# Routing logits of the last tile taken from the residual rows with folded router weights, in a two-layer diffusion step with mixture of experts

## The chip, the core and the metric

The kernel runs on 1 core of one Trainium2 chip. The metric is device time in microseconds (us), lower is better. A core has TensorE (PE; matmuls and transposes), VectorE (DVE), ScalarE (ACT), GpSimd (POOL) and SyncE (SP), which run their own instruction streams and meet at semaphores, and 16 DMA engines.

## The reference

Two groups of tokens, 128 context rows and 256 latent rows of width 1024, pass through two layers that share one set of weights. What matters here is the end of the first half of a layer and the router:

```
x = LN_affine(alpha * x + gate1 * (concat(A, B, C) @ W_out))     # LN(.) * ln1_g + ln1_b
h = LN(x) * (1 + scale2) + shift2
scores = sigmoid(h @ w_router)                                   # 16 experts in 4 groups
gates: best group by (scores + b_router), its best two experts, weights normalised
x = LN_affine(alpha * x + gate2 * MoE(h))
```

A, B and C are neighbourhood attention, a gated convolution and differential attention. shift1, scale1, gate1, shift2, scale2 and gate2 come from the condition vector (one for context, one for latents) by a matmul. LN is a plain normalisation over the 1024 columns with eps 1e-5. All is float32.

## The kernel before, in words

The 384 rows are three tiles of 128 (tile 0 is context, tiles 1 and 2 are latent); `x` stays in SBUF. A layer runs: input projection (L549, L552), attention in 18 steps with the modulation vectors 2 to 5 computed among them (L503), output projection (`out_proj`, L639: four column groups of 8 matmuls for each tile, 96 in a layer, two records for each float32 matmul), two normalisations and the modulation (VectorE), the router, the routing tables (VectorE, L1496 to L1648), and then the expert blocks, which gather rows of `h2` from DRAM by index and stream the weights of the experts that have tokens. Each engine's order is written out by hand; engines wait on semaphores.

After the projection VectorE takes the tiles in turn. `first_residual` (L1422) multiplies y by gate1 into `wide`, adds alpha * x and takes statistics; `first_gain` (L1453) centres and scales x with ln1's gain and bias and takes statistics again; `modulate` (L1457) centres and scales into `h2` and counts `h2_ready`. Tile 2's residual comes in three parts (`last_residual`, L1431), as its columns get ready, with tile 1's modulation between them. Each centring (L1409) and scaling (L1414) is one pass over 1024 columns. The power that gives 1/std of each set of statistics is taken by GpSimd (L1713).

The router of a tile is: `router_T` (L655), eight transposes of `h2` in two PSUM banks; ScalarE copies them to `hT` (L1099); `router` (L662), eight matmuls of 32 columns of weights into four row groups (L669); ScalarE copies that (L1106); a matmul with `fold` adds up the groups (L675); ScalarE takes exp(-logit) into `rt` (L1111). TensorE and ScalarE do these steps tile by tile. VectorE, after two small copies (L1496, L1497), waits for the logits of all tiles and starts the routing (L1500). In layer 0 TensorE also computes the first two modulation vectors of layer 1, in halves (`first_mods`, L515): the first half ahead of the routers, the second behind them. Behind the routers, when VectorE's mask is ready, L886 and L889 place the tokens.

PSUM slots are A, B, C (two banks each), D and E (one each). `psum_plan` lists which product uses which slot in which turn; `claim` waits for the slot's last reader. GpSimd's queue issues its DMAs in order: gate_b (L1762, gate1 broadcast) when the modulation rows have been stored to DRAM (`mod_rows`), mod2_b (L1765) when attention has ended. `h2` rows go to DRAM from SP's queue (L419). At the start GpSimd loads the router's constants (L1728 to L1730) before it takes the roots for tiles 1 and 2 (L1703).

## Time and profile before

| | us |
|---|---|
| median of 3 timed runs (lowest to highest) | 929.68 (929.44 to 930.47) |
| the profiled execution | 925.57 |
| its span, from the first to the last instruction | 923.9 |
| TensorE busy in the span | 738.1 (80%) |
| VectorE busy | 318.3 (34%) |
| ScalarE busy | 216.4 (23%) |
| GpSimd busy | 110.3 (12%) |

Busy time is an average over stages with different limits. What a change in one stage is worth is read from the chain of waits in that stage: it goes back from the last instruction, at each step to what released it, or to the instruction before it on the same engine. In a timeline a row is one or more like instructions on an engine; the bracket at the end is how long the engine had been idle before, and what released it. L numbers are lines of the kernel; a line can be that of a helper used in several places (L487 for all transposes, L1409 and L1414 for all centrings and scalings).

### The profile page before, as it was taken

To read this page: it belongs to the slowest core of one execution; us is meant where nothing else is said; L and a number is where in the kernel's file an instruction comes from. 1 tells how busy PE (TensorE), PEld (TensorE's weight loads), DVE (VectorE), ACT (ScalarE), POOL (GpSimd) and SP (SyncE) were. 2 spreads that over 40 slices of the span, in tenths; PEclk is the share of its full clock that TensorE was granted. 3 is DMA by queue.
4 is the path that set the end of the run, shared out by engine and by line. 5 is a ranking of instruction groups with operands and counts; after the bars stand their busy time and mean duration, and the time that the engine had idled before them with its cause. 6 is when DMAs were issued, how large, how long until landed. Compare 5 with 4: busy or idle time off the path is not lost.

```text
span 923.9 us, 13456 instructions
## 1 busy us (share of the span) xinstructions
PE 738.1 (80%) x4038; PEld 467.3 (51%) x4039; DVE 318.3 (34%) x757; ACT 216.4 (23%) x508; POOL 110.3 (12%) x162
## 2 busy tenths in 40 slices
PE   4899999877983799999149999987799349899810
PEld 1685565545862454545038655555488225445400
DVE  0203203553597300010282221245628761000137
ACT  0421011554011122322124001055500112122310
POOL 0420100000001111113243000000000111011030
PEclk9899999999997799999759999999999669999955
DMA  9992496597066998796492423329421389952141
GB/s 375 407 311 112 155 400 233 208 382 313 8 228 251 383 419 310 270 428 230 150 365 105 177 91 110 130 78 390 194 92 46 121 358 418 424 198 98 47 160 68
DMA packets 38036, 213.45 MB, mean 231 GB/s; under 512 B 7025, under 2 KB 7617, under 8 KB 21073
## 3 DMA queue, kind: packets, MB, share of 16 engines
q1 hardware_dynamic: 19152, 157.39, 43.0%
q0 software_dynamic: 12352, 40.99, 12.2%
q10 hardware_dynamic: 6464, 14.23, 4.3%
q8 instruction: 35, 0.57, 0.2%
q14 instruction: 33, 0.26, 0.1%
HBM read 194.70 MB, written 27.33 MB: 240 GB/s over the span
## 4 chain that ended last, share of the span: by engine, by line
PE 67%; DVE 13%; issue 7%; DMA 6%; ACT 2%; POOL 2%; ACTq 1%; SPq 0%; DVEq 0%; POOLq 0%
PE psum L552 20%; PE psum L705 8%; PE psum L549 7%; PE psum L639 6%; PE psum L714 6%; PE psum L731 4%; PE psum L503 3%; PE psum L742 3%; PE psum L684 3%; PE psum L487 3%; DMA big<-in_weights 2%; DMA v_sb<-h_rows,gcol 1%; POOL shared L1836 1%; PE psum L571 1%; DVE stats L1220 1%
## 5 line engine op out<-in xcount | busy, mean ns | idle before, releaser
L552 PE MATMUL psum<-big 128*128 128x384 f32 x576 | 186.8, 486 | 0.0
L552 PEld LDWEIGHTS psum<-big 128*128 128x128 f32 x576 | 109.1, 190 | 74.8
L1656 DVE SCALAR_TENSOR_TENSOR shared<-shared,psum 128x256 f32<-128x256 f32 x28 | 11.8, 421 | 227.5 <-ACT shared L1141 227.5
L639 PE MATMUL psum<-big 128*128 128x256 f32 x384 | 83.4, 379 | 1.6 <-ACT big L1070 1.6
L639 PEld LDWEIGHTS psum<-big 128*128 128x128 f32 x384 | 72.8, 190 | 11.8 <-issue 2.0
L714 PE MATMUL psum<-big,shared 128*64 128x256 f32 x576 | 74.4, 416 | 3.8 <-ACT shared L1130 2.2
L705 PE MATMUL psum<-big,shared 128*128 128x512 f32 x160 | 72.3, 606 | 0.7 <-issue 0.4
L549 PE MATMUL psum<-big 128*128 128x256 f32 x288 | 66.4, 392 | 1.2 <-ACT big L953 1.2
L549 PEld LDWEIGHTS psum<-big 128*128 128x128 f32 x288 | 56.3, 197 | 10.0 <-ACT big L953 2.0
L714 PEld LDWEIGHTS psum<-big,shared 128*64 128x64 f32 x576 | 45.9, 150 | 27.9 <-issue 9.9
L487 PE MATMUL psum<-const,big 128*128 128x128 f32 x104 | 20.0, 316 | 40.9 <-ACT big L946 28.7
L705 PEld LDWEIGHTS psum<-big,shared 128*128 128x128 f32 x160 | 30.2, 194 | 36.1 <-issue 36.1
L1356 DVE TENSOR_REDUCE mxs<-psum 128x2 f32<-128x768 f32 (+1 forms) x36 | 28.0, 778 | 41.3 <-PE psum L571 40.5
L487 PEld LDWEIGHTS psum<-const,big 128*128 128x128 f32 x104 | 13.9, 172 | 53.8 <-issue 32.5
L742 PE MATMUL psum<-big,shared 128*64 128x512 f32 x144 | 36.0, 620 | 4.2 <-ACT shared L1154 4.2
L976 ACT ACTIVATE shared<-psum 128x384 f32<-128x384 f32 x24 | 11.8, 492 | 110.8 <-PE psum L552 110.8
L1034 ACT ACTIVATE big<-psum,mxs 128x384 f32<-128x384 f32 (+1 forms) x72 | 35.9, 506 | 7.5 <-PE psum L487 2.8
L1316 DVE TENSOR_TENSOR wide<-shared,const 128x256 f32<-128x256 f32 x16 | 6.8, 425 | 87.2 <-ACT shared L974 60.4
L731 PE MATMUL psum<-big,shared 128*128 128x512 f32 x80 | 36.0, 592 | 0.0
L515 PE MATMUL psum<-big,condT 128*32 128x256 f32 x256 | 19.9, 459 | 17.3 <-DMA big<-in_weights 8.2
L1141 ACT ACTIVATE shared<-psum 128x256 f32<-128x256 f32 x28 | 10.8, 384 | 97.1 <-PE psum L705 51.8
L1136 ACT ACTIVATE shared<-psum 128x1024 f32<-128x1024 f32 x26 | 26.6, 1025 | 18.8 <-PE psum L684 18.8
(262 smaller groups left out, 850.6 us busy)
## 6 DMA issues: line engine op xcount, KB each, us to landing
big<-in_weights SPq DMA_DIRECT2D x80, 1024.0 KB, 7.1
big<-in_experts SPq DMA_DIRECT2D x22, 2048.0 KB, 14.6
big<-in_experts SPq DMA_DIRECT2D x22, 1024.0 KB, 11.5
moe_rows<-ln_b POOLq DMA_DIRECT2D x3, 3584.0 KB, 26.7
moe_rows<-shared ACTq DMA_DIRECT2D x10, 512.0 KB, 3.1
moe_rows<-shared ACTq DMA_DIRECT2D x36, 128.0 KB, 7.0
ln_b<-in_ln POOLq DMA_DIRECT2D x4, 1024.0 KB, 7.8
gate_b<-mod_rows POOLq DMA_DIRECT2D x4, 1024.0 KB, 7.6
```

Of the source, the lines that this page charges most:

```text
L487: ins = pe.transpose(out[:, k * P:(k + 1) * P], src(k), ident)
L503: ins = pe.matmul(out[32 * g:32 * g + 32, :], condT[:, k, :], w[n][:, k, :], start=(k == 0), stop=(k == KC - 1), skip_group_check=True)
L549: ins = pe.matmul(bank(name)[:, 0:256], hT[:, k, part * P:(part + 1) * P], w[piece][:, k, :], start=(k == 0), stop=(k == KC - 1))
L552: ins = pe.matmul(bank(name)[:, 0:T], w[piece][:, k, part * P:(part + 1) * P], hT[:, k, :], start=(k == 0), stop=(k == KC - 1))
L639: ins = pe.matmul(out, mix[:, k, t * P:(t + 1) * P], w[:, k, :], start=(k == 0), stop=(k == KC - 1), skip_group_check=True)
L684: ins = pe.transpose(psA[:, k * P:(k + 1) * P], xg[b].rearrange("p (a k) -> p a k", k=KC)[:, :, k], ident)
L705: ins = pe.matmul(psD, xT[:, k * P:(k + 1) * P], w[:, 2 * DE * k:2 * DE * k + 2 * DE], start=(k == 0), stop=(k == KC - 1))
L714: ins = pe.matmul(psD[HALF * j:HALF * j + HALF, 0:DE], xT[:, k * P:k * P + HALF], w[:, 2 * DE * k + DE * j:2 * DE * k + DE * j + DE], star ...
L731: ins = pe.matmul(psC[:, 512 * n:512 * n + 512], hidT[:, k * P:(k + 1) * P], w[:, UP + D * k + 512 * n:UP + D * k + 512 * n + 512], start= ...
L742: ins = pe.matmul(psC[HALF * n:HALF * n + HALF, 0:512], hidT[:, HALF * k:HALF * k + HALF], w[:, UP + D * k + 512 * n:UP + D * k + 512 * n ...
L1034: ins = act.activation(probs[:, i % 3, m, 0:nk], src, ACT.Exp, bias=mxs[:, i % 3, m:m + 1], accum_out=rsum[:, i % 3, m:m + 1])
L1356: ins = dve.tensor_reduce(mxs[:, i % 3, :], bank(name, 2)[:, :, 0:nk], AX.X, ALU.max, negate=True)
```

## The change

For tile 2 the logits are no longer computed from h but from the residual rows r = alpha * x + gate1 * y. With mean m1 and root r1 of the first normalisation, and m2, r2 of the second, the router's sum over h is linear in r, so the gain of ln1 and (1 + scale2) are multiplied into the router's weights, and the means are taken out by subtracting a row from the weights ("centred" weights). What is left is logits = r2 * (r1 * (r @ W') - b') + shift row, where W', b' and the shift row do not depend on the rows.

- GpSimd loads ln1's gain and bias as columns once for both layers at the start (`ln_col`, two DMAs), and in each layer shift2 and 1 + scale2 of the latents as columns (`mod_col`, in runs of 8 floats) ahead of gate_b.
- VectorE forms four products of the router's weights with these columns and reduces them, after its last attention step and ahead of the wait for gate1. TensorE sums them over the partitions with a matmul of ones (`sums`), placed in `out_proj` behind the second column group of tile 0. VectorE turns the sums into `folded_w`, `fold_b` and the rest.
- After the last part of tile 2's residual VectorE signals `x_last`, and TensorE transposes x itself. VectorE goes on with both normalisations and the modulation of tile 2, which the experts still need; its first pass writes to `wide`, and x is overwritten only after the transposes. Before the last scaling it applies the two roots to tile 2's logits, and ScalarE takes their exponential.
- TensorE does all transposes, then all three routers, then the three folds. Both halves of `first_mods` come behind them. ScalarE's copies are grouped in the same way; `logitT` has a buffer for each tile.

```
@@ -147,10 +147,11 @@
     jobs += [(("y", t), "ABC"[t]) for t in range(TILES)]
+    jobs.append(("sums", "E"))
     jobs.append(("ylast", "D"))
     for t in range(TILES):
-        jobs += [(("h2T", t, 0), "ABC"[2 * t % 3]), (("h2T", t, 1), "ABC"[(2 * t + 1) % 3]),
-                 (("logitT", t), "E"), (("logit", t), "E")]
+        jobs += [(("h2T", t, 0), "ABC"[2 * t % 3]), (("h2T", t, 1), "ABC"[(2 * t + 1) % 3])]
+    jobs += [(("logitT", t), "EDA"[t]) for t in range(TILES)] + [(("logit", t), "EDE"[t]) for t in range(TILES)]
     jobs.append(("place", "E"))
@@ -211,13 +212,15 @@
         condT = sb("condT", [P, KC, 32])
+        mod_col = sb("mod_col", [P, 2, KC])
+        ln_col = sb("ln_col", [P, DEPTH, 2, KC])
         kout = cache[:, 0:768]
         conds = head[:, 528:560].rearrange("p (a c k) -> p a c k", a=2, c=2)
-        logitT = head[:, 640:768]
+        logitT = head[:, 384:768].rearrange("p (t n) -> p t n", t=TILES)
         mrow1 = head[:, 0:512].rearrange("p (v n) -> p v n", v=2)
@@ -267,6 +270,13 @@
         yo = [shared[:, 4096 + D * b:4096 + D * b + D] for b in range(3)]
+        folded_w = shared[:, 4096:4096 + KC * E + E]
+        fold_terms = shared[:, 4352:4864].rearrange("p (n k e) -> p n k e", n=4, k=KC)
+        fold_part = shared[:, 4864:4864 + 4 * E + 2]
+        ones_f = shared[:, 4992:5120]
+        fold_sum = shared[:, 5120:5120 + 4 * E + 2]
+        fold_u, fold_v, fold_b, last_logit = (shared[:, 5200 + E * n:5200 + E * n + E] for n in range(4))
+        fold_tmp = shared[:, 5376:5376 + KC * E].rearrange("p (k e) -> p k e", k=KC)
         fetched = [shared[:, 1024 * i:1024 * i + 1024] for i in range(6)]
@@ -298,6 +308,8 @@
         logitT_ready = sem("logitT_ready")
+        mod_col_in, fold_parts, fold_ready = sem("mod_col_in"), sem("fold_parts"), sem("fold_ready")
+        x_last, last_logit_ready, last_exp = sem("x_last"), sem("last_logit_ready"), sem("last_exp")
         mask_ready, sel_ready, sidx_ready = sem("mask_ready"), sem("sel_ready"), sem("sidx_ready")
@@ -640,6 +652,10 @@
                             release_with(ins)
+                    if t == 0 and n == 1:
+                        pe.wait_ge(fold_parts, L + 1)
+                        claim(pe, L, "sums")
+                        produced(pe.matmul(bank("sums")[:, 0:4 * E + 2], ones_f, fold_part, start=True, stop=True), "sums")
                     if t == 2 and n == 1:
@@ -653,26 +669,36 @@
             def router_T(L, t):
-                pe.wait_ge(h2_ready, 3 * L + t + 1)
+                src = x if t == 2 else h2
+                if t == 2:
+                    pe.wait_ge(x_last, L + 1)
+                else:
+                    pe.wait_ge(h2_ready, 3 * L + t + 1)
                 for part in range(2):
                     transposes(("h2T", t, part), KC // 2,
-                               lambda k: h2[:, t, :].rearrange("p (a k) -> p a k", k=KC)[:, :, part * (KC // 2) + k])
+                               lambda k: src[:, t, :].rearrange("p (a k) -> p a k", k=KC)[:, :, part * (KC // 2) + k])
             def router(L, t):
+                w = folded_w if t == 2 else routw
+                if t == 2:
+                    pe.wait_ge(fold_ready, L + 1)
                 claim(pe, L, ("logitT", t))
                         k = part * 4 + g
-                        ins = pe.matmul(bank(("logitT", t))[32 * g:32 * g + 32, 0:P], routw[:, k * E:k * E + 2 * E],
+                        ins = pe.matmul(bank(("logitT", t))[32 * g:32 * g + 32, 0:P], w[:, k * E:k * E + 2 * E],
                                         hT[:, k, t * P:(t + 1) * P], start=(part == 0), stop=(part == 1),
                 produced(ins, ("logitT", t))
+            def logits(L, t):
                 pe.wait_ge(logitT_ready, 3 * L + t + 1)
                 claim(pe, L, ("logit", t))
-                produced(pe.matmul(bank(("logit", t))[:, 0:E], logitT, fold[:, :], start=True, stop=True), ("logit", t))
+                produced(pe.matmul(bank(("logit", t))[:, 0:E], logitT[:, t, :], fold[:, :], start=True, stop=True),
+                         ("logit", t))
             def tokens_T(i):
@@ -865,17 +891,19 @@
                     out_proj(L, t)
+                router_T(L, 0)
+                router_T(L, 1)
+                router_T(L, 2)
+                pe.wait_ge(constb_ready, 7)
+                router(L, 0)
+                router(L, 1)
+                router(L, 2)
+                logits(L, 0)
+                logits(L, 1)
+                logits(L, 2)
                 with pe.If(L < DEPTH - 1):
                     first_mods(lambda j: item(L, NEXT0 + j), 0)
-                router_T(L, 0)
-                pe.wait_ge(constb_ready, 7)
-                router(L, 0)
-                router_T(L, 1)
-                router(L, 1)
-                router_T(L, 2)
-                router(L, 2)
-                with pe.If(L < DEPTH - 1):
                     first_mods(lambda j: item(L, NEXT0 + j), 1)
@@ -1099,23 +1127,28 @@
                                                 bank(name).rearrange("p (b q) -> p b q", q=P), copy), name)
-                def logit_exps(t):
+                def logitT_out(t):
                     name = ("logitT", t)
                     await_product(act, L, name)
-                    act.activation(logitT, bank(name)[:, 0:P], copy).then_inc(logitT_ready, 1)
+                    act.activation(logitT[:, t, :], bank(name)[:, 0:P], copy).then_inc(logitT_ready, 1)
                     act.wait_ge(logitT_ready, 3 * L + t + 1)
                     act.sem_inc(free[plan[name][0]], 1)
+                def logit_exps(t):
                     name = ("logit", t)
                     read_out(act.activation(rt[:, 0, t * E:(t + 1) * E], bank(name)[:, 0:E], ACT.Exp, scale=-1.0), name)
-                h2T_out(0)
+                for t in range(TILES):
+                    h2T_out(t)
+                for t in range(TILES):
+                    logitT_out(t)
                 logit_exps(0)
-                h2T_out(1)
                 logit_exps(1)
-                h2T_out(2)
-                logit_exps(2)
+                act.wait_ge(last_logit_ready, L + 1)
+                act.activation(rt[:, 0, 2 * E:3 * E], last_logit, ACT.Exp, scale=-1.0).then_inc(last_exp, 1)
                 with act.If(L < DEPTH - 1):
@@ -1289,7 +1322,7 @@
                 pre_stats(t, 0)
-            dve.wait_ge(router_in_s, 48)
+            dve.wait_ge(router_in_s, 80)
             dve.tensor_copy(constb[:, 0:P], wide[:, 0:P]).then_inc(constb_ready, 1)
@@ -1401,6 +1434,39 @@
                     link(ins)
+                route_w = routw[:, 0:KC * E].rearrange("p (k e) -> p k e", k=KC)
+                norm_col = ln_col[:, bass.ds(L, 1), :, :].rearrange("p u v k -> p (u v) k")
+                def over_experts(col):
+                    return col.rearrange("p (k u) -> p k u", u=1).broadcast_to([P, KC, E])
+                def over_chunks(row):
+                    return row.rearrange("p (u e) -> p u e", u=1).broadcast_to([P, KC, E])
+                dve.wait_ge(mod_col_in, 16 * (L + 1))
+                link(tt(fold_terms[:, 0, :, :], route_w, over_experts(mod_col[:, 1, :]), ALU.mult))
+                link(tt(fold_terms[:, 1, :, :], fold_terms[:, 0, :, :], over_experts(norm_col[:, 0, :]), ALU.mult))
+                link(tt(fold_terms[:, 2, :, :], fold_terms[:, 0, :, :], over_experts(norm_col[:, 1, :]), ALU.mult))
+                link(tt(fold_terms[:, 3, :, :], route_w, over_experts(mod_col[:, 0, :]), ALU.mult))
+                link(dve.tensor_reduce(fold_part[:, 0:4 * E].rearrange("p (n e) -> p n e", n=4),
+                                       fold_terms.rearrange("p n k e -> p n e k"), AX.X, ALU.add))
+                link(dve.tensor_reduce(fold_part[:, 4 * E:4 * E + 2], norm_col, AX.X, ALU.add))
+                link(dve.memset(folded_w[:, KC * E:KC * E + E], 0.0))
+                dve.memset(ones_f, 1.0).then_inc(fold_parts, 1)
+                await_product(dve, L, "sums")
+                read_out(dve.tensor_copy(fold_sum, bank("sums")[:, 0:4 * E + 2]), "sums")
+                await_read(dve, L, "sums")
+                link(ts(fold_u, fold_sum[:, 0:E], 1.0 / D, None, ALU.mult))
+                link(stt(fold_v, fold_u, fold_sum[:, 4 * E:4 * E + 1], fold_sum[:, E:2 * E], ALU.mult, ALU.subtract))
+                link(ts(fold_v, fold_v, 1.0 / D, None, ALU.mult))
+                link(stt(fold_b, fold_u, fold_sum[:, 4 * E + 1:4 * E + 2], fold_sum[:, 2 * E:3 * E], ALU.mult, ALU.subtract))
+                link(tt(fold_tmp, over_experts(norm_col[:, 0, :]), over_chunks(fold_u), ALU.mult))
+                link(tt(fold_tmp, fold_terms[:, 1, :, :], fold_tmp, ALU.subtract))
+                tt(folded_w[:, 0:KC * E].rearrange("p (k e) -> p k e", k=KC), fold_tmp, over_chunks(fold_v), ALU.add)\
+                    .then_inc(fold_ready, 1)
                 dve.wait_ge(gate1_in, 16 * (L + 1))
@@ -1444,6 +1510,8 @@
                     link(stt(x[:, t, c], x[:, t, c], ALPHA, wide[:, c], ALU.mult, ALU.add))
+                    if part == 2:
+                        dve.sem_inc(x_last, 1)
                     thirds = stats[:, 1:3, :, :].rearrange("p a b s -> p (a b) s")
@@ -1469,8 +1537,21 @@
                 last_residual(2)
-                first_gain(2)
-                modulate(2)
+                centred(2, 7, wide[:, 0:D], ln_b[:, 0, :])
+                dve.wait_ge(rstd_ready, 9 * L + 5)
+                await_product(dve, L, ("h2T", 2, 1))
+                link(stt(x[:, 2, :], wide[:, 0:D], lnv[:, 1, 1:2], ln_b[:, 1, :], ALU.mult, ALU.add))
+                dve.sem_inc(gained, 1)
+                norm_stats(L, 8, x[:, 2, :])
+                centred(2, 8, h2[:, 2, :], mod2_b[:, 1, 1, :])
+                await_product(dve, L, ("logit", 2))
+                read_out(stt(last_logit, bank(("logit", 2))[:, 0:E], lnv[:, 1, 1:2], fold_b, ALU.mult, ALU.subtract),
+                         ("logit", 2))
+                await_read(dve, L, ("logit", 2))
+                dve.wait_ge(rstd_ready, 9 * L + 6)
+                stt(last_logit, last_logit, lnv[:, 2, 1:2], fold_sum[:, 3 * E:4 * E], ALU.mult, ALU.add)\
+                    .then_inc(last_logit_ready, 1)
+                scaled(L, 8, h2[:, 2, :], mod2_b[:, 1, 0, :]).then_inc(h2_ready, 1)
                 def v16(n):
@@ -1495,8 +1576,9 @@
                 dve.tensor_copy(from_block[:, 0:1], tab[:, T_FIRST:T_FIRST + 1]).then_inc(from_ready, 1)
-                for t in range(TILES):
+                for t in range(2):
                     await_read(dve, L, ("logit", t))
+                dve.wait_ge(last_exp, L + 1)
                 link(ts(v16(1), v16(0), 1.0, None, ALU.add))
@@ -1728,6 +1810,9 @@
             pool.dma_start(broute[:, :], brouter_in.partition_broadcast(P)).then_inc(router_in_s, 16)
+            for l in range(DEPTH):
+                pool.dma_start(ln_col[:, l, :, :], ln_in[l, 0:2, :].rearrange("v (p k) -> p v k", k=KC))\
+                    .then_inc(router_in_s, 16)
             for t in (1, 2):
@@ -1759,6 +1844,7 @@
                 stop_here(pool, "pool")
+                pool.dma_start(mod_col[:, :, :], mod_d[1, 1:3, :].rearrange("v (p k) -> p v k", k=KC)).then_inc(mod_col_in, 16)
                 pool.dma_start(gate_b[:, :, :], mod_d[:, 0, :].partition_broadcast(P)).then_inc(gate1_in, 16)
```

## Rows read from the trace of the kernel before

**Rows 1.** Chain of waits, layer 0: start us, us, engine tile line, instructions.

```profile
224.64 27.88 PE psum L639 x128
...
252.54 1.24 DVE wide L1425
...
268.20 3.66 PE psum L515 x64
...
281.20 0.20 DVE rt L1500
...
301.32 9.15 DMA v_sb<-h_rows,gidx
```

**Rows 2.** Chain of waits, layer 1, from the last modulation to the routing.

```profile
722.86 1.29 DVE shared L1414
...
724.20 1.99 PE psum L487 x8
...
728.84 0.20 DVE rt L1500
```

**Rows 3.** Timeline, VectorE, layer 0, tile 2: start, us, engine line op, tiles, [idle].

```profile
268.11 0.42 DVE L1446 SCALAR_TENSOR_TENSOR x<-x,wide 128x256 f32<-128x256 f32 x1
...
270.83 1.28 DVE L1414 SCALAR_TENSOR_TENSOR x<-x,lnv,ln_b 128x1024 f32<-128x1024 f32 x1
...
275.50 1.28 DVE L1414 SCALAR_TENSOR_TENSOR shared<-shared,lnv,big 128x1024 f32<-128x1024 f32 x1
...
276.88 0.15 DVE L1497 CAST from_block<-tab 128x1 uint32<-128x1 f32 x1
```

**Rows 4.** Timeline, layer 0, from the end of attention to the first residual.

```profile
216.90 0.80 POOL L1762 DMA_DIRECT2D gate_b<-mod_rows  x1 [9.18 <-DMA mod_rows<-mrow]
...
220.64 0.42 DVE L1375 TENSOR_SCALAR big<-big,rinv 128x384 f32<-128x384 f32 x1
...
224.64 41.68 PE L639 MATMUL psum<-big 128*128 128x256 f32 x192 [0.78 <-ACT big L1070]
...
238.73 1.22 DVE L1425 TENSOR_TENSOR wide<-psum,gate_b 128x1024 f32<-128x1024 f32 x1 [17.66 <-PE psum L639]
```

**Rows 5.** Timeline, VectorE, small instructions of the routing in layer 0.

```profile
290.88 0.16 DVE L1567 TENSOR_SCALAR gidx<-psum 128x1 uint32<-128x1 f32 x1 [0.20 <-PE psum L905]
...
291.19 0.43 DVE L1570 TENSOR_TENSOR wide<-const,rt 128x256 f32<-128x256 f32 x1 [0.15 <-DVE gidx L1567]
...
294.98 0.29 DVE L1591 TENSOR_TENSOR wide<-st,const 128x132 f32<-128x132 f32 x1
...
307.23 0.52 DVE L1645 TENSOR_REDUCE wide<-wide 128x22 f32<-128x352 f32 x1
```

**Rows 6.** Timeline, TensorE and ScalarE, layer 1, transposes and routers.

```profile
714.36 1.15 PE L487 MATMUL psum<-const,shared 128*128 128x128 f32 x8 [0.67 <-DVE shared L1414]
...
715.10 1.09 ACT L1099 ACTIVATE big<-psum 128x512 f32<-128x512 f32 x2 [43.33 <-PE psum L487]
...
718.83 0.82 PE L669 MATMUL psum<-big,routw 128*32 128x128 f32 x16 [0.33 <-ACT big L1099]
...
720.12 0.39 PE L675 MATMUL psum<-fold,head 128*128 128x16 f32 x2 [0.47 <-ACTq L1108]
...
724.20 1.97 PE L487 MATMUL psum<-const,shared 128*128 128x128 f32 x8 [3.69 <-DVE shared L1414]
```

**Rows 7.** Timeline, TensorE, layer 0, the placing matmuls.

```profile
286.80 0.31 PE L886 MATMUL psum<-maskb,constb 128*128 128x16 bf16 x6 [2.26 <-DVE maskb L1512]
```

**Rows 8.** Instructions and transfers that touch mod_rows, both layers.

```profile
DMA to landing us min/median/max: 5.8/7.6/9.8
```

**Rows 9.** DMA issues: out<-in engine op xcount, KB each, median us to landing.

```profile
moe_rows<-ln_b POOLq DMA_DIRECT2D x3, 3584.0 KB, 26.7
...
convp<-in_conv POOLq DMA_DIRECT2D x2, 4.0 KB, 6.5
```

**Rows 10.** Timeline, GpSimd, at the start of the program.

```profile
35.62 0.19 POOL L1703 TENSOR_TENSOR lnv<-mv,half 128x1 f32<-128x1 f32 x1 [2.75 <-DVE mv L1236]
```

## The prediction, made before the changed kernel had run

> **What bounds the kernel now.** I read the chain of waits first, around the end of each layer's output projection, because the change lies there. In layer 0 the chain runs on TensorE (L639), passes to VectorE at 252.54 when tile 1's y is full, and reaches L1500, the first instruction of the routing, at 281.20 [rows 1]. Its last stop before the routing is not VectorE: the first half of the next layer's modulation (L515, 3.66 us at 268.20) delays the transposes of tiles 0 and 1, and the three tiles then go through TensorE and ScalarE one behind the other. In layer 1 there is no such half; VectorE itself is last, its modulation of tile 2 starts at 722.86, and then come transposes (1.99 us), copies, router, fold and exponential, until L1500 starts at 728.84 [rows 2]. After L1500 everything hangs on the routing: the gathers of token rows (the first on the chain, 9.15 us from 301.32) start from its indices [rows 1]. So what counts is when L1500 starts. Second I read the timeline of VectorE for the last tile [rows 3] and its idle time before the first y [rows 4].
>
> **What goes.** Tile 2's modulated rows are finished 1.28 us after 275.50, at 276.78 [rows 3]; L1500 starts 4.42 us later [rows 1]. In layer 1 they are finished at 722.86 + 1.28 = 724.14, and L1500 comes 4.70 us later [rows 2, 3]. In the changed kernel the transposes of tile 2 take x as soon as the residual is written, at 268.11 + 0.42 = 268.53, which is 447.36 later, 715.89, in layer 1 (275.50 to 722.86 gives the shift) [rows 2, 3]. The logits then need no finished tile 2, only its two variances, and all of TensorE's and ScalarE's part can lie beside VectorE's normalisation.
>
> **What VectorE gets on the path.** The normalisations themselves stay: two centrings, two scalings, the statistics, as many passes of 1.28 us as before, one of them into another buffer. New are one semaphore instruction after the residual (0.04, an estimate: a fifth of a small instruction) and two instructions on 128x16 before the last scaling. The first reads PSUM and must be seen before the second: L1567, a like read, starts 0.31 before the next one [rows 5]. The second I take at 0.2, near the 0.18 that lie between the small instructions here. Together 0.55. Then the last scaling, and behind it L1496 and L1497, which used to lie in the wait: from the start of the scaling to that of L1497 are 276.88 - 275.50 = 1.38, and 0.22 more to L1500, so 1.60 [rows 3]. ScalarE's exponential of the last logits has those 1.60 to run in. L1500 thus starts at 275.50 + 0.55 + 1.60 = 277.65 in layer 0 and at 725.01 in layer 1: 3.55 and 3.83 earlier, 7.38 together. With the added instructions at nothing it would be at most 4.42 + 4.70 = 9.12.
>
> **Does TensorE keep up?** In layer 1 its transposes start at 714.36 and take 1.15 a tile; ScalarE's copies are 1.09 a tile from 715.10; a router is 0.82 [rows 6]. Grouped: 24 transposes end at 714.36 + 3.45 = 717.8 (x is there at 715.89), VectorE overwrites x at 270.83 + 447.36 = 718.19 [rows 3], 0.4 later. Copies end at 718.4, three routers at 717.8 + 2.5 = 720.3, the copy and the fold of three tiles some 1.4 later (one fold matmul is 0.39 [rows 6]; the slot of tile 0 must be read before tile 2's), 721.7. VectorE asks for tile 2's logits at 722.9: 1.2 to spare, so I cost this at nothing. In layer 0 the projection ends at 224.64 + 41.68 = 266.3 [rows 4], and by the same steps the logits are done 8 later, at 274.3. Both halves of L515 now come behind them, 2 x 3.66 [rows 1], until 281.7; the placing matmuls (L886) started 5.6 after L1500 [rows 7], so are due near 283.3. That wait hides the halves; without it, what is left of them would stand before L886.
>
> **The folding itself.** VectorE adds 9 instructions before the sums and 8 behind them. Before: four products of 128 elements at 0.29 (the 132-element L1591), a reduction of 512 at about 0.7 (L1645 takes 0.52 for 352), four small ones: some 2.5 us. Behind: a copy, four small ones, three products, some 2.2 [rows 5]. VectorE is free at 220.64 + 0.42 = 221.06 and idles 17.66 until 238.73 [rows 4]; both parts fit. TensorE starts the projection at 224.64 with 192 records in 41.68, 0.217 each, and meets the wait for the parts behind 32 of them, at 231.6 [rows 4]; the second part then ends near 234.3, before 238.73. What does not hide is the matmul of the sums: it stands in the projection, and tile 1's y, which the chain waits for, comes that much later. Nearest rows: a pair of 0.39 with 16 columns, alone, and 0.43 for a pair of 256 columns in the stream [rows 4, 6]. With its wait I take 0.3, bounds 0.1 and 0.6: 0.6 in two layers.
>
> The Trainium skill, VectorE: DVE Perf Modes, Rules for kernel authors, says of chained operations to minimise their number, since each pays its flush. By it the 17 instructions, 4.7 us by the rows, would be a bad trade for 3.7 saved if they stood on the path, and the sum would be 2 x (4.7 - 3.7) + 0.6 = 2.6 us slower; the trace shows 17.66 us of idle time where they stand.
>
> **Transfers.** POOL issues the read of two modulation rows as columns ahead of gate_b, at 216.90; its issue is at most 0.8 as that of gate_b, and gate_b, landing 9.8 later at the most [rows 4, 8], is in long before 238.73. The columns come in runs of 32 bytes; convp, in runs as short, landed in 6.5 [rows 9], reads of these rows in 5.8 to 9.8 [rows 8]: 224.2 to 227.5. With 2.5 of work the parts are ready by 230.0 against 231.6. No stall; it begins with a landing at 229.1, 11.4 after an issue that ends at 217.7. The two column loads at the start cost POOL two issues where it idled 2.75 before L1703 [rows 10]: nothing; uncovered 1.6, at gate_b's 0.8 each.
>
> **Sum.** 7.38 - 0.6 = 6.8 us off the profiled 925.57: 918.8. The timed median of 929.68 is 4.1 above that execution; the difference carries over: 922.9. Bounds: 9.1 - 0.2 = 8.9 (920.8) and 6.8 - 0.6 - 1.6 = 4.6 (925.1).
>
> **Rivals.** (a) VectorE waits for tile 2's logits: tile 2's transposes in layer 1 took 1.97 for 8 where tile 0's took 1.15 [rows 6]. If the grouped work ran like that, three tiles' transposes would be 2.5 later and routers 1.8, less 1.2 to spare: 3.1 a layer. In one layer: gain 3.7, 926.0; in both nearly nothing. For it: TensorE had been idle for 3.69 before the slow ones, and in the new order it waits too, for copies and for x. Against: these waits are short, and tile 0's transposes, which followed the projection after 0.67, took 1.15 [rows 6]. (b) The gain is given back behind the routing: the gather of 9.15 us ends the wait there [rows 1], and if the row stores or the expert loads set its end, an earlier index buys nothing: 929.7. Against: tile 2's rows are ready at most 1 us later than now, near 277.7, some 20 us before the second gather, and the expert loads are themselves issued from the routing's results, so they move with it. (c) Slower: the columns land late. Everything hangs on one wait in the middle of the projection. A stall of 3.4 a layer eats the gain, that is a landing 14.8 after the issue. The longest landing of POOL's loads and stores is 26.7, for 3.5 MB [rows 9]; at a landing of twice the 9.8, the stall is 8.2 a layer, and the time 922.9 + 16.4 = 939.3. For it: weights are streaming then, and 256 short runs are the worst shape in the kernel. Against: of the reads of these rows none took over 9.8 [rows 8], and the short runs 6.5 [rows 9].
>
> On (c), the Trainium skill, DMA: Bandwidth & Descriptors, Bandwidth, calls transfers under 64 KB descriptor-dominated, which speaks against so small a read; its fixed cost of about 2.0 us would put the landing (an estimate from that page) near 220, and the 4 KB row of 6.5 is longer, so the row decides.
>
> **How the numbers follow.** Forecast 0.70; (a) 0.14; (b) 0.09; (c) 0.07. The range is 920.8, the bound of the costs, to 926.8, which takes in (a) in one layer. What a measurement of this kernel can tell from no change is 0.2%, 1.9 us: faster holds the forecast and nearly all of (a), 0.83; same (b) and (a) in both layers, 0.10; slower (c), 0.07.
>
> **What would show it.** L1500 should start about 1.6 behind the start of tile 2's last scaling, and VectorE's wait of over 4 us for the logits should be gone; L1425 of tile 1 should start about 0.3 later after TensorE's start of the projection; TensorE's records of L639 should show one gap of at most 0.6, not several us; tile 2's eight transposes should take about 1.15. Wrong it is if VectorE idles before the first instruction on the last logits, or if the span from L1500 to the first expert block grows.

## The result and the profile after

The changed kernel took 918.56 us, median of 4 runs (915.99 to 925.6), against 929.56 (927.4 to 930.47) for the kernel before: 0.9899 of its time, 95% interval 0.9862 to 0.9936. The forecast was 922.9, its range 920.8 to 926.8. Faster was right; the time lies 2.2 us under the range.

The profiled execution took 920.87 us, its span 919.2. The page's first line and its row of busy times (us, share of the span, instructions):

```profile
span 919.2 us, 13497 instructions
PE 736.9 (80%) x4042; PEld 469.1 (51%) x4043; DVE 328.0 (36%) x793; ACT 215.7 (23%) x508; POOL 114.9 (13%) x166
```

VectorE is busy for 328.0 us where it was for 318.3: it does 9.7 us more work in a shorter time.

Line numbers have moved: the projection L639 is now L651, the first y's L1425 is L1491, the scaling L1414 is L1480, the transposes L487 are L499, the router L669 is L692, the logits' fold L675 is L700, the modulation L515 is L527, and the routing begins at L1582 instead of L1500. The chain of waits of the changed kernel, layer 0 and then layer 1 (start us, us, engine tile line, instructions), answers to [rows 1, 2]:

```profile
227.44 7.14 PE psum L651 x32
...
234.76 20.79 PE psum L651 x96
255.57 1.24 DVE wide L1491
...
279.41 1.20 DVE shared L1480
281.09 0.46 DVE rt L1583
...
300.98 8.87 DMA v_sb<-h_rows,gidx
...
669.68 7.14 PE psum L651 x32
...
697.81 1.24 DVE wide L1491
...
721.64 1.20 DVE shared L1480
723.33 0.46 DVE rt L1583
```

In both layers VectorE now holds the chain from tile 1's y to the routing, without a stop at transposes, copies or a router. The timeline of the changed kernel, layer 0 (start us, us, engine line op, tiles, [idle before]), answers to [rows 3, 4, 6]:

```profile
224.12 0.29 DVE L1449 TENSOR_TENSOR shared<-routw,mod_col 128x128 f32<-128x128 f32 x1 [1.04 <-DMA mod_col<-mod_rows]
...
227.11 0.17 DVE L1457 MEMSET shared<- 128x128 f32 x1
...
234.42 0.33 PE L658 MATMUL psum<-shared 128*128 128x66 f32 x2
...
236.67 0.29 DVE L1467 TENSOR_TENSOR shared<-shared 128x128 f32<-128x128 f32 x1
241.83 1.22 DVE L1491 TENSOR_TENSOR wide<-psum,gate_b 128x1024 f32<-128x1024 f32 x1 [4.87 <-PE psum L651]
...
269.61 2.08 PE L499 MATMUL psum<-const,shared 128*128 128x128 f32 x16 [0.27 <-DVE shared L1480]
...
271.82 1.15 PE L499 MATMUL psum<-const,x 128*128 128x128 f32 x8
...
272.91 1.08 PE L692 MATMUL psum<-big,routw 128*32 128x128 f32 x32
273.81 0.62 PE L692 MATMUL psum<-big,shared 128*32 128x128 f32 x16
...
274.15 1.28 DVE L1543 SCALAR_TENSOR_TENSOR x<-wide,lnv,ln_b 128x1024 f32<-128x1024 f32 x1
...
275.19 0.39 PE L700 MATMUL psum<-fold,head 128*128 128x16 f32 x2 [0.21 <-ACT rt L1142]
...
277.47 1.31 DVE L1475 SCALAR_TENSOR_TENSOR shared<-x,mv,big 128x1024 f32<-128x1024 f32 x1
278.90 0.23 DVE L1548 SCALAR_TENSOR_TENSOR shared<-psum,lnv,shared 128x16 f32<-128x16 f32 x1
279.17 0.23 DVE L1552 SCALAR_TENSOR_TENSOR shared<-shared,lnv 128x16 f32<-128x16 f32 x1
279.32 1.28 DVE L1480 SCALAR_TENSOR_TENSOR shared<-shared,lnv,big 128x1024 f32<-128x1024 f32 x1
...
280.87 0.19 DVE L1582 TENSOR_SCALAR rt<-rt 128x48 f32<-128x48 f32 x1
...
286.14 0.19 DVE L1594 CAST maskb<-rt 128x48 bf16<-128x48 f32 x1
...
278.56 4.95 PE L527 MATMUL psum<-big,condT 128*32 128x256 f32 x85 [0.25 <-issue]
286.46 0.33 PE L914 MATMUL psum<-maskb,constb 128*128 128x16 bf16 x6 [2.95 <-DVE maskb L1594]
```

The routing starts 280.87 - 279.32 = 1.55 behind the start of the last scaling; before it was 281.20 - 275.50 = 5.70 [rows 1, 3], of which VectorE waited 4.17, as the timeline of before shows:

```profile
281.20 0.19 DVE L1500 TENSOR_SCALAR rt<-rt 128x48 f32<-128x48 f32 x1 [4.17 <-ACT rt L1111]
```

After the change L1582 shows no wait. The last logits' two instructions stand just ahead of that scaling, and L1548 shows no idle time before it: TensorE's last fold ended at 275.19 + 0.39 = 275.58, 3.3 earlier. The transposes of x end at 272.97, 1.2 before L1543 overwrites x. The next layer's modulation, L527, ends at 283.51, and TensorE then waits 2.95 for the mask. Near the top, VectorE's partial sums of the folding ("the parts") are ready at 227.28 and TensorE takes them at 234.42; the second part of the folding ends at 236.96, 4.87 of idle time before the first y is there.

Since an execution's length moves by several us of its own, I compare stretches, from first instruction to first instruction. "Work" is the stretch that the change touches, from the first L651 to the routing (L639 to L1500 before). All in us, from one profile each; in the first row, 281.20 - 224.64 = 56.56 [rows 1] and 923.9 - 728.84 = 195.06 [rows 2].

| profile | work, layer 0 | routing to layer 1's projections | work, layer 1 | routing to the end |
|---|---|---|---|---|
| before | 56.56 | 195.33 | 56.84 | 195.06 |
| after | 53.43 | 196.89 | 53.43 | 196.09 |
| grouping alone | 59.08 | 200.91 | 58.82 | 195.49 |
| folding alone | 61.50 | 196.82 | 56.76 | 196.89 |
| columns late | 59.15 | 198.07 | 60.25 | 194.12 |
| after, routing held back | 57.00 | 197.39 | 56.99 | 192.91 |
| last pass off VectorE | 52.42 | 199.12 | 52.41 | 198.02 |

The work is 3.13 and 3.41 shorter, 6.54 together. These two columns repeat: 56.56 and 56.84 in three profiles of before, 53.41 to 53.43 in seven of after and of kernels that differ from it elsewhere. The other columns do not: in unchanged copies, routing to the end is 192.88 to 196.09.

### The profile page after: what moved, and what is told of

Its sections match the earlier page's. It is cut to its first block, busy times and chain, and to the rows that moved or that the text cites. A ratio compares the mean times of both kernels' runs of the same rounds, so it can differ in the third digit from the quotient of the medians.

```text
span 919.2 us, 13497 instructions
## 1 busy us (share of the span) xinstructions
PE 736.9 (80%) x4042; PEld 469.1 (51%) x4043; DVE 328.0 (36%) x793; ACT 215.7 (23%) x508; POOL 114.9 (13%) x166
## 4 chain that ended last, share of the span: by engine, by line
PE 67%; DVE 14%; issue 7%; DMA 6%; POOL 2%; ACT 2%; ACTq 1%; SPq 0%; DVEq 0%; POOLq 0%
PE psum L564 20%; PE psum L731 8%; PE psum L561 7%; PE psum L651 6%; PE psum L740 6%; PE psum L757 4%; PE psum L515 3%; PE psum L768 3%; PE psum L710 3%; DMA big<-in_weights 2%; PE psum L499 2%; DMA v_sb<-h_rows,gcol 1%; POOL shared L1922 1%; DVE stats L1253 1%; PE psum L583 1%
## 5 line engine op out<-in xcount | busy, mean ns | idle before, releaser
L651 PE MATMUL psum<-big 128*128 128x256 f32 x384 | 83.8, 380 | 1.6 <-ACT big L1098 1.6
L651 PEld LDWEIGHTS psum<-big 128*128 128x128 f32 x384 | 72.7, 190 | 11.6 <-issue 2.0
L499 PE MATMUL psum<-const,big 128*128 128x128 f32 x104 | 20.0, 316 | 40.8 <-ACT big L974 28.8
L499 PEld LDWEIGHTS psum<-const,big 128*128 128x128 f32 x104 | 13.9, 173 | 53.5 <-issue 43.9
L527 PE MATMUL psum<-big,condT 128*32 128x256 f32 x256 | 20.4, 460 | 15.7 <-DMA big<-in_weights 8.0
L1795 POOL TENSOR_TENSOR lnv<-lnv,half 128x1 f32<-128x1 f32 x18 | 16.4, 913 | 121.7 <-DVE lnv L1260 106.6
```

The costliest lines, as they stand in the source:

```text
L499: ins = pe.transpose(out[:, k * P:(k + 1) * P], src(k), ident)
L651: ins = pe.matmul(out, mix[:, k, t * P:(t + 1) * P], w[:, k, :], start=(k == 0), stop=(k == KC - 1), skip_group_check=True)
```

## Experiments

**Unchanged copies**, to learn what a measurement of this kernel is worth.

> The kernel before, unchanged, timed against itself. Theory A (the change earns about 6.5 us between the start of the output projection and the start of the routing, in two layers; the rest of the measured 11.0 is the moment at which TensorE's clock comes up early in the program and at the start of layer 1, which differs from execution to execution): the runs spread over 3 to 8 us, median difference within 2 us of zero. Theory B (the change itself earns 4 us more somewhere else): runs of the kernel before lie close together, within 3 us, as the first four did (927.4 to 930.5).

> The changed kernel, unchanged, in more runs. Theory A: median 5 to 8 us under the kernel before in the same job, runs spread over 5 to 10 us, and in the profile the stretch from the first L651 to L1582 is again 53.4 us in both layers (56.6 and 56.8 before). Theory B: 10 to 12 us under it, with something besides those two stretches shorter by 4 us in the profile.

The copy of before: 927.48, median of 12, ratio 1.0013 (0.9997 to 1.003). The copy of after: 917.62, median of 6, ratio 0.9899 (0.9869 to 0.993). The gain repeats: 9.5 between the medians measured together, between the ranges of the two theories. So does the spread: copies of after ran from 912.77 to 921.53. Another copy of after ran later:

> The changed kernel a third time, for the size of the part that the two stretches don't explain: they gave 3.13 + 3.41 = 6.54 us in each of its two profiles, the medians 9.4 and 11.0. Theory A (the rest is the draw of when TensorE's clock comes up, the same for both kernels on the average): median over all runs so far comes down towards 6.5 to 8 under the kernel before. Theory B (the changed kernel draws better than the one before in some stage): it stays at 9 to 11, and the profile shows one of the stages between the stretches (first projections, attention, expert blocks) short again.

919.51, median of 6, ratio 0.991 (0.9891 to 0.9929). Over all 18 runs of after that this document has, the gain comes down to 8.1. One source of the spread is seen ahead of the changed stretches. The timelines of a copy of before and, below it, of this copy of after, at the first projections (same columns as above):

```profile
32.26 9.42 PE L549 MATMUL psum<-big 128*128 128x256 f32 x32 [0.61 <-ACT big L953]
```

```profile
32.47 7.17 PE L561 MATMUL psum<-big 128*128 128x256 f32 x32 [0.61 <-ACT big L981]
```

The same 32 records, started within 0.2 of each other, take 9.42 or 7.17. The windows view of the two, of 32 to 34 us and 34 to 36 us, shows why. Each row has the stretch and its length, then busy time and count of TensorE, its weight loads, VectorE, ScalarE and GpSimd, then the granted clock (1.00 is full speed), the DMA share and GB/s:

```profile
32.00:34.00 2.00, 1.74 (x4) 1.48 (x5) 0.00 (x0) 2.00 (x7) 0.87 (x2) 0.50 0.99 406
34.00:36.00 2.00, 2.00 (x6) 1.55 (x6) 1.49 (x3) 0.65 (x2) 0.17 (x1) 0.50 1.05 420
```

```profile
32.00:34.00 2.00, 1.53 (x7) 1.37 (x8) 0.00 (x0) 2.00 (x6) 2.00 (x4) 1.00 1.03 424
34.00:36.00 2.00, 2.00 (x11) 1.77 (x10) 1.50 (x3) 0.86 (x3) 0.57 (x2) 1.00 1.00 403
```

One execution runs them at 1.2 GHz, the other at 2.4. I call this a draw of the clock, since one and the same kernel shows both: before, as profiled, had the fast draw here (7.17), its copy the slow one (9.42); after, as profiled, had the slow one (9.47), this copy of it the fast one. The Trainium skill (TensorE: Matmul & The Clock Gate, Part 1: The HAM clock gate) says that the number of slow matmuls changes from run to run, and that the penalty is under 1% of a typical span. The rows agree: 2.25 of 925 is 0.24%. Here that is a third of what the change saves in its two stretches (6.54).

**Grouping alone**: TensorE and ScalarE in the new order, all three tiles from modulated rows.

```diff
# shortened
-first_mods(..., 0); router_T(L,0); router(L,0); router_T(L,1); ... first_mods(..., 1)
+router_T(L,0); router_T(L,1); router_T(L,2)
+router(L,0); router(L,1); router(L,2); logits(L,0); logits(L,1); logits(L,2)
+first_mods(..., 0); first_mods(..., 1)
```

> Only the grouping: transposes of all tiles, then the three routers, then the folds, both halves of the next layer's first modulation behind them; tile 2's logits still from its modulated rows, no folded weights. By the steps of the prediction the routers of tiles 0 and 1 now stand behind tile 2's transposes, so from the end of the modulation follow 8 transposes, three routers and the folds: about 1 us later than before in layer 0 and about 3 us in layer 1 (at the lower clock): 3 to 5 us slower than before. Rival: the grouping by itself pays, because layer 0 no longer has L515 ahead of the transposes: 1 to 3 us faster.

934.73, median of 6, ratio 1.0093 (1.0063 to 1.0124): slower, by about 8.6, and more than expected. Its timeline in layer 0:

```profile
280.28 1.97 PE L487 MATMUL psum<-const,shared 128*128 128x128 f32 x8 [8.68 <-DVE shared L1420]
...
286.65 0.19 DVE L1506 TENSOR_SCALAR rt<-rt 128x48 f32<-128x48 f32 x1 [6.24 <-ACT rt L1117]
...
291.93 0.19 DVE L1518 CAST maskb<-rt 128x48 bf16<-128x48 f32 x1
...
295.41 0.31 PE L890 MATMUL psum<-maskb,constb 128*128 128x16 bf16 x6 [0.32 <-issue]
295.89 0.23 DVE L1529 COPY rt<-psum 128x64 f32<-128x64 f32 x1 [2.94 <-PE psum L893]
```

TensorE idles 8.68 until tile 2's rows are there, its transposes then take 1.97, and VectorE waits 6.24 for the logits. What I had left out is the modulation: it now begins behind the logits and ends after the mask (291.93 + 0.19), so that the placing matmuls L890 come right behind it and VectorE waits 2.94 for them. With the work 2.52 and 1.98 longer, that accounts for 7.4 of the 8.6. In the changed kernel the modulation ends 2.8 before the mask (283.51 against 286.33). This is the loss that the prediction named for the case that the cover is gone.

**Folding alone**: the new logits in the old per-tile order, the first modulation half ahead.

```diff
# shortened, against the changed kernel
-router_T(L,0); router_T(L,1); router_T(L,2); router(L,0); ...; first_mods(..., 0)
+first_mods(..., 0); router_T(L,0); router(L,0); logits(L,0); router_T(L,1); ...
```

> Only the folding: tile 2's logits from x with folded weights, but TensorE's and ScalarE's order as before, tile by tile, with the first half of the modulation ahead of the routers. VectorE may overwrite x only behind tile 2's transposes, which now stand behind the routers of tiles 0 and 1: in layer 0 they end near 278.8 where VectorE is ready at 270.8 (8 us of waiting, L1500 about 4.5 later than before), in layer 1 near 721.7 against 718.2 (L1500 about 0.3 earlier). Sum with the matmul of the sums: 4 to 6 us slower than before. Rival: the folding is what pays and the order hardly matters: 4 to 7 us faster.

931.83, median of 12, ratio 1.004 (1.0009 to 1.007): slower, by about 3.7 (0.8 to 6.5 by the interval) where 4 to 6 was expected. Its timeline in layer 0:

```profile
278.09 1.12 PE L499 MATMUL psum<-const,x 128*128 128x128 f32 x8
...
279.36 1.29 DVE L1538 SCALAR_TENSOR_TENSOR x<-wide,lnv,ln_b 128x1024 f32<-128x1024 f32 x1 [8.16 <-PE psum L499]
```

VectorE must not overwrite x until it has been transposed, and these transposes stand last in the old order: 8.16 of idle time. The work is 4.94 longer in layer 0, and in layer 1, where no modulation half is ahead, 0.08 shorter. So neither half pays: grouping removes the wait that folding brings, folding the wait that grouping brings.

**Columns late**, rival (c): the read of the two rows moved behind the last of the modulation loads.

```diff
-pool.dma_start(mod_col, ...)   # ahead of gate_b
...
+pool.dma_start(mod_col, ...)   # behind mod2_b
```

> The changed kernel with the read of the modulation columns issued behind gate_b and mod2_b instead of ahead of them. It prices rival (c) of the prediction. In the profile of the changed kernel mod2_b is issued at 227.25; the columns would be issued at 228 and land 4.7 to 9.8 later, 3.2 us of folding follow, and TensorE would wait for the parts from 234.4 to 236 to 242: 2 to 8 us a layer in the middle of the output projection, all of it on the chain: 4 to 15 us slower than the changed kernel. If the wait had slack that the prediction did not see: no difference.

934.04, median of 8, ratio 1.0054 (1.0033 to 1.0075): slower than before by 5, than the copy of after measured with it (919.51) by 14.5. Its timeline in layer 0:

```profile
227.23 0.72 POOL L1851 DMA_DIRECT2D mod_col<-mod_rows  x1
...
234.38 0.29 DVE L1449 TENSOR_TENSOR shared<-routw,mod_col 128x128 f32<-128x128 f32 x1 [11.29 <-DMA mod_col<-mod_rows]
...
237.58 0.44 PE L658 MATMUL psum<-shared 128*128 128x66 f32 x2 [3.76 <-DVE shared L1457]
```

The columns are used 7.15 after their issue began, and TensorE stands for 3.76 before the sums. The windows view of the same kernel (columns as above), of the 4 us behind the stall and the 4 after them:

```profile
238.00:242.00 4.00, 4.00 (x13) 3.21 (x12) 1.92 (x8) 0.00 (x0) 0.00 (x0) 0.57 0.00 0
242.00:246.00 4.00, 4.00 (x20) 3.54 (x19) 0.00 (x0) 0.00 (x0) 0.00 (x0) 1.00 0.02 4
```

TensorE is busy in all of both, but gets through 13 records in the first at a granted clock of 0.57 and through 20 in the second at 1.00: of the 5.72 that the work is longer than in the changed kernel, about 2 are not the stall itself; the slow records behind it stand there. In the same windows of the changed kernel the clock is 1.00 throughout, with 20 and 21 records. Rival (c) was a real danger with a price above its stall, and in the change it has 7.1 us of room.

**TensorE kept busy**, to remove the slow draw at the start: extra matmuls without use before the first projections and, in the first two, before layer 1.

```diff
# shortened
-first_mods(first_item, 0)
-first_mods(first_item, 1)
+first_mods(first_item, 0, 2)     # two extra matmuls behind the weight items
+first_mods(first_item, 1, 2)
+busy(1, ...)                     # before and behind first_mods_T
...
+busy(8, ident, const[:, 0:512])  # ahead of layer 1, not in the third kernel
```

> The kernel before, with matmuls on constants into a free PSUM bank while TensorE waits: between the weight arrivals at the start, and for about 10 us ahead of layer 1's first transposes. They should keep TensorE at its full clock into the first projections. Theory A: the first-projection stages (32.95 to 35.45 us in layer 0 and 34.45 to 36.00 in layer 1 from profile to profile) become 31 to 33 in both, so 3 to 6 us off, and the spread of the runs gets smaller. If the clock has nothing to do with the spread: no change, or slower by what the added matmuls delay.

> The same two additions in the changed kernel. Theory A: 6 to 8 us under the warm kernel of before, that is 10 to 13 under the kernel before. Theory B (the change itself earns 9 to 11): 9 to 11 under the warm one of before, if what it earns lies elsewhere than in the first projections; if it lies in the first projections, 6.5 under it. In the profile both first-projection stages are 31 to 33.

> The changed kernel with filler matmuls between the weight arrivals at the start alone (without those ahead of layer 1, which stood 3 us in the way of layer 1's transposes in the profile of the warm kernels). Theory A: input projection of the keys and queries (L564's first) always starts near 65.3 us, where it starts at 65.2 to 65.4 or at 67.5 to 67.8 in the profiles so far, so up to 2.4 us off in those executions that drew the low clock and nothing in the others: 0.5 to 2 us faster than the changed kernel on the average. Rival: the fillers cost as much as they bring, no change.

Before with them: 928.08, median of 12, ratio 1.0009 (0.9991 to 1.0028). After with them: 921.47, median of 6, 0.9921 (0.99 to 0.9942). After with those of the start only: 922.12, median of 12, 0.9948 (0.9927 to 0.9968). The first 32 records did take 7.17 in all three profiles. None was faster than what it was made from. Routing to layer 1's projections became 199.15 and 200.07. The timeline of after with both additions shows that this was lost in the expert blocks, ahead of the eight added matmuls (L539):

```profile
398.81 8.80 PE L737 MATMUL psum<-big,shared 128*128 128x512 f32 x16 [0.18 <-issue]
...
447.34 3.63 PE L774 MATMUL psum<-big,shared 128*64 128x512 f32 x8 [2.14 <-ACT shared L1200]
...
468.37 8.56 PE L539 MATMUL psum<-const 128*128 128x512 f32 x16 [17.39 <-DVE lnv L1273]
478.68 1.16 PE L499 MATMUL psum<-const,big 128*128 128x128 f32 x8 [1.75 <-ACT big L987]
```

Two groups of 16 records took 8.80 here and 7.11 in the changed kernel as profiled, and the last eight took 3.63 against 1.94; before with both additions shows one 8.80 and the 3.63. The eight added matmuls did not stand in the way: they ended 1.75 before layer 1's transposes could start, in the other kernel 0.1 before. Why the expert blocks ran slow in these two profiles is not shown. The third kernel has no matmuls added ahead of layer 1 and still was not below the copies of after: its mean is 2.3 above that of the 18 runs, its median level with the two runs of after measured with it (921.55 and 922.7). This is a miss that I can't explain. Its runs spread from 916.8 to 925.4, so the draw at the start is not the only source of the spread.

**Single profiles**, one run each, of before and twice of after, to see whether time is won outside the two stretches.

> The kernel before once more, for its stages. The two stretches 56.6 and 56.8 again; what differs between the executions lies in the first projections, the attention and the expert blocks. If the changed kernel draws better on the average (theory B), the sum outside the two stretches is above the 811.2 to 812.9 that the changed kernel showed; theory A: within 810 to 813 as well.

> The changed kernel once more, for its stages: the two stretches at 53.4 each, the rest of the span 809 to 813. A first matmul group of layer 1's expert blocks after the long gather (16 records of 128x512) takes 8.8 or 7.1 us, by where the clock comes up.

> The same: the two stretches at 53.4 each, the rest of the span 809 to 813 in theory A. If the rest is under 809 in this one and the last, theory B gains: something outside the stretches is shorter in the changed kernel.

927.34, 921.55 and 922.7. The rest of the execution was no shorter after: 923.9 - 56.56 - 56.84 = 810.5 in the first profile of before, 811.8 and 812.3 in the others; 812.3 in the first of after, 812.9 and 811.2 in its two copies, 813.1 and 814.2 in these two, a little above the 809 to 813 expected.

**After, with the routing held back**: three chained passes without use on VectorE, so that the routing starts a little later than before.

```diff
 dve.wait_ge(last_exp, L + 1)
+for _ in range(3):
+    link(dve.memset(wide[:, 0:D], 0.0))
```

> The changed kernel with three chained fills of wide (1024 columns, about 1.1 us each by the rate of the smaller fills) on VectorE ahead of the routing's first instruction, in both layers: the stretch from the projection to the routing gets the length that it had before (56.6 and 56.8), and all else stays changed. Theory A (the gain is the two stretches, 6.5 us, and nothing else): the time is that of the kernel before within 1 us. Theory B (the change also earns 1.5 us or more outside them, as the pooled runs, 8.1 us faster with an interval of 6.7 to 9.5, would allow): still 1.5 to 3 us faster than the kernel before.

926.62, median of 12, ratio 0.9984 (0.9962 to 1.0005). The work is 57.00 and 56.99, so 3.57 and 3.56 longer than in the changed kernel, 7.1 together, and the time is 7.2 above the 18 runs of after and its copies (by means and by medians; 5.4 to 9.1 from resampling the runs). Within that interval, what VectorE's chain loses before the routing is lost whole. Against before, the work is 0.6 longer and the time 0.8 shorter by the medians, 1.5 by the ratio, with an interval from 3.5 shorter to 0.5 longer: that all of the gain lies in the two stretches fits, and a small gain elsewhere is not excluded.

**The last pass off VectorE**: tile 2's last scaling done by ScalarE, its addition by GpSimd, to beat both kernels.

```diff
# without the semaphores between the engines
-scaled(L, 8, h2[:, 2, :], mod2_b[:, 1, 0, :])
+act.activation(h2[:, 2, :], h2[:, 2, :], copy, scale=lnv[:, 2, 1:2])
+pool.tensor_tensor(h2[:, 2, :], h2[:, 2, :], mod2_b[:, 1, 0, :], ALU.add)
```

> The changed kernel with tile 2's last scaling taken off VectorE: ScalarE multiplies by the root behind the last exponential, GpSimd adds the shift. The routing then starts about 1.1 us earlier (0.35 instead of 1.47 behind the second instruction on the last logits) in each layer: stretches of 52.3 instead of 53.43. Tile 2's rows are ready about 2.3 us later (1.2 us on ScalarE, some 2.3 on GpSimd, by 3.4 for 1536 columns, against 1.28 on VectorE), and the first gather, 8 us later still, hides it. Theory A: 2 us faster than the changed kernel, 8 to 10 under the kernel before. If the row stores end the wait for the first gather: no change or slower.

923.19, median of 7, ratio 0.9939 (0.9908 to 0.9969): not faster than the changed kernel, where 2 us were expected. The routing did start earlier, work 52.42 and 52.41 as forecast. Then its timeline shows in layer 0:

```profile
277.68 0.36 DVE L1575 TENSOR_TENSOR wide<-rt 128x192 f32<-128x192 f32 x1
277.84 2.43 POOL L1860 TENSOR_TENSOR shared<-shared,big 128x1024 f32<-128x1024 f32 x1 [2.92 <-ACT shared L1155]
278.07 2.41 DVE L1576 TENSOR_TENSOR wide<-rt 128x192 f32<-128x192 f32 x1
...
280.52 0.36 DVE L1577 TENSOR_TENSOR wide<-wide,const 128x192 f32<-128x192 f32 x1
```

A product that takes 0.36 on either side takes 2.41 while GpSimd's addition runs, and both end within 0.21 of each other: 2.05 given back, twice the 1.0 won. No kernel that I ran beat the changed one.

## Where the prediction was right, and the step that failed

**Start of the routing.** Right. From the start of the last scaling 1.55 was measured for 1.60, and VectorE's waits for logits, 4.17 and 4.44 before, are gone. VectorE's 9.7 us more of busy time answer to the forecast of 4.7 a layer for the folding, and none of the folding's work stands on the path.

**What VectorE gets.** 0.55 was forecast, 0.79 measured: the last scaling starts 279.32 - 277.47 = 1.85 behind its centring instead of 1.35 (0.50), L1543 is 1.44 behind its own instead of 1.34, tile 2's centring comes 0.12 later behind its residual, where the new semaphore instruction stands, and 0.07 come between tile 1's y and tile 2's. The two small instructions were costed at 0.51 and measured 0.50; the semaphore was costed at 0.04 and measured 0.12; the other 0.17, around L1543 and between the residuals, was costed at nothing.

**The sums.** 0.3 a layer was forecast, 0.23 measured: tile 1's y is taken 255.57 - 227.44 = 28.13 behind the first L651, for 252.54 - 224.64 = 27.90 [rows 1].

**TensorE and the folding.** Right that both are hidden, and too careful on the room: 3.3 us for the logits in both layers (1.2 forecast for layer 1), mostly because the 48 router records run without a wait between the tiles, in 1.5 (272.91 to 274.43) where 2.5 was forecast; 7.1 us for the parts (1.6 forecast). The columns' first use stands 4.8 after their issue began, earlier than the 5.8 to 9.8 of the reads of these rows [rows 8]. The modulation in one piece behind the logits ends before the mask, as worked out; the grouping alone shows what the opposite costs.

**Rivals.** (a) did not occur: the 24 transposes took 2.08 and 1.15, the pace of tile 0's before, while in the grouping alone tile 2's eight took 1.97 behind 8.68 of idle time. (b) did not occur: the gather on the chain starts 300.98 - 280.87 = 20.11 behind the routing's start, for 20.12 before [rows 1], and with the routing held back the loss, within its interval, came out in the time. (c) did not occur, and is priced by the late columns.

**The sum and the range: here the prediction failed.** The net gain was forecast at 6.8, and the two stretches gave 6.54. The failing step is the one that turned the gain into a time: "The timed median of 929.68 is 4.1 above that execution; the difference carries over: 922.9". It treated a median of three runs as the kernel's own time, although the profiled execution lay 4.1 below it, twice the 1.9 that the prediction took a measurement to be good for. Over 95 runs of before and its copy the mean is 927.4, single runs 922.5 to 934.1: the base was 2.3 too high. The working's own 918.8, from the profiled execution, lies nearer to the result, but not for a better reason: that execution had a fast draw of the clock at its start. And the range held only the bounds of the costs, none for the base or for the four runs to be measured; its lower end, 920.8, is where the better base puts the time itself (927.4 - 6.54 = 920.9), while single runs of after reach from 912.8 to 925.6 and the mean of 18 is 919.3.

The 11.0 between the two medians of the result thus add up as 6.54 in the two stretches, 2.2 because the four runs of before lay above the mean of the 95, 0.7 because the four of after lay below the mean of the 18, and 1.6 that is not located. The 2.9 in the middle are luck of the runs.

**What stays open.** 927.4 - 919.3 is 8.1, with an interval of 6.7 to 9.5 from resampling the runs, against 6.54 in the two stretches. Some 1.6 us is not located. The rest of the span is no shorter in the profiles of after, and the routing held back leaves either reading. The gain between medians measured together also differs: 9.5, 8.3, and 4.6 for the two single runs of after. The 1.6 may be a shift in how often the fast draws come, or eight profiles may be too few. The mean granted clocks, 0.911 in the runs of before and 0.913 in the 18 of after, do not decide it: as an estimate, the change itself makes that difference, as it lifts the clock of layer 1's work, 48 to 50 of some 737 us of TensorE's busy time, from 0.94 to 0.97.

## What to carry to other kernels

When logits depend on a row only through its mean, its variance and a linear map, fold the map into the weights in an idle stretch: then transposes and the router run beside the normalisation, not behind it. Move the order of the other engines with it: here folding alone and grouping alone each made the kernel slower, and only both together made it faster. When a gain of under 1% is forecast, first see how far single runs of the kernel before lie apart, and put that into the base and the range.

## What the runs showed of the hardware that was not expected

A VectorE instruction stood still for nearly the whole of a GpSimd instruction. VectorE's product of 128x192 (two inputs) took 2.41 us instead of 0.36 while GpSimd's sum of 128x1024 took 2.43; in layer 1 it took 2.38 beside one of 2.40. The Trainium skill (SBUF — State Buffer, SBUF: two separate sides) says that the two share a pair of ports which is an exclusive lock, taken by a VectorE instruction with two SBUF inputs against a GpSimd one that reads SBUF, and that the loser fully blocks. The rows agree; the side that lost here is VectorE, the one on the path.

A stall of TensorE costs more than its length: behind 3.76 of idle time it ran 13 records in 4 us of unbroken work, where the changed kernel runs 20 or 21; the granted clock was 0.57 against 1.00.

The same 32 records ahead of the changed stretches take 7.17 us in two of the eight profiles of before, after and their copies, with a granted clock of 0.96 to 1.00 from 32 us on, and 9.02 to 10.06 in the other six, with 0.50 until 36 us. The runs of the kernel before spread over 11 us.
